# Paired score chunks in a differential-attention block: one 1024-wide mask add and exp in place of two 512-wide ones

## What was changed

Two adjoining PSUM banks become one tensor of 1024 columns; two such pairs replace the four rotating score banks. `ztmp` becomes two buffers of 1024 columns and `PT` three. A step has one mask add (the mask is read twice through a broadcast) and one exp, each over both chunks; each of the four matmuls after it reads a half of the wide `PT`. The order of the program is otherwise as it was.

```diff
-        banks = [es.enter_context(nc.psum_tensor("pb%d" % i, [128, 512], F32)) for i in range(8)]
+        pp = [es.enter_context(nc.psum_tensor("pp%d" % i, [128, 1024], F32)) for i in range(2)]
+        banks = [pp[i // 2][:, (i % 2) * 512:(i % 2 + 1) * 512] for i in range(4)]
+        banks += [es.enter_context(nc.psum_tensor("pb%d" % i, [128, 512], F32)) for i in range(4, 8)]
...
-            PTs = [sb("PT%d" % i, [128, TS], BF16, ka) for i in range(6)]
+            PT2s = [sb("PT%d" % i, [128, 2 * TS], BF16, ka) for i in range(3)]
...
-            ztmp = [sb("ztmp%d" % i, [128, TS], F32, ka) for i in range(2)]
+            ztmp = [sb("ztmp%d" % i, [128, 2 * TS], F32, ka) for i in range(2)]
...
                         for c in range(2):
-                            bk, bkB = nextbank()
-                            MM(bk[:, :], KT[64 * c:64 * c + 64, hh, kt * 128:(kt + 1) * 128], QT[64 * c:64 * c + 64, hh, :],
-                               True, True, [KTB[kt // 4], QTb], [bkB], signal=(c == 1))
...
+                            bi = 2 * p + c
+                            MM(banks[bi][:, :], KT[64 * c:64 * c + 64, hh, kt * 128:(kt + 1) * 128], QT[64 * c:64 * c + 64, hh, :],
+                               True, True, [KTB[kt // 4], QTb], [bankB[bi]], signal=(c == 1))
...
-                                TT(dve, ztmp[zi][:], bk[:, :], masks[:, mi, :], ALU.add, [bkB, masksB], [ztB[zi]])
-                                src, srcB = ztmp[zi], ztB[zi]
-                            ACT(pt[:, :], src[:, :], AF.Exp, [srcB, btabB], [ptB], bias=btab[:, col:col + 1], scale=0.125)
...
+                            TT(dve, ztmp[zi][:, :].rearrange("p (c q) -> p c q", c=2), pp[p][:, :].rearrange("p (c q) -> p c q", c=2),
+                               masks[:, mi, :].unsqueeze(1).broadcast_to([128, 2, TS]), ALU.add, pB + [masksB], [ztB[zi]])
+                            ACT(pt2[:, :], ztmp[zi][:, :], AF.Exp, [ztB[zi], btabB], [pt2B], bias=btab[:, col:col + 1], scale=0.125)
+                        else:
+                            ACT(pt2[:, :], pp[p][:, :], AF.Exp, pB + [btabB], [pt2B], bias=btab[:, col:col + 1], scale=0.125)
...
+                        pts = [(pt2[:, 0:TS], pt2B), (pt2[:, TS:2 * TS], pt2B)]
                         for c in range(2):
                             pt, ptB = pts[c]
...
                             MM(Ob[:, :], Vt[:, kt, hh, 0:128], pt[:, :], kt == 0, kt == nkt - 1, [ptB, VB[kt // 4]], [ObB], signal=False)
                             MM(Lb[:, :], onesb[:, :], pt[:, :], kt == 0, kt == nkt - 1, [ptB, onesB], [LbB], signal=True)
```

More of the change, by code:

```diff
@@ L210, in barrier @@
                         e.wait(Ev(b.sem, b.semcnt))
-        rot = {"i8": 0, "i4": 0}
+        rot = {"i8": 0, "i4": 0, "pp": 0}
         inflight = set()
@@ L429, in build_program @@
             wkvB, wqB = DB("wkv"), DB("wq")
-            PTB = [Buf("PT%d" % i) for i in range(6)]
+            PT2B = [Buf("PT%d" % i) for i in range(3)]
             masksB, btabB, rowaB = DB("masks"), DB("btab"), DB("rowa")
@@ L495, in emit_qk @@
                         hh, kt = steps[idx]
-                        pair = []
-                        for c in range(2):
-                            bk, bkB = nextbank()
-                            MM(bk[:, :], KT[64 * c:64 * c + 64, hh, kt * 128:(kt + 1) * 128], QT[64 * c:64 * c + 64, hh, :],
-                               True, True, [KTB[kt // 4], QTb], [bkB], signal=(c == 1))
-                            pair.append((bk, bkB))
-                            inflight.add(banks.index(bk))
-                        sbanks[idx] = pair
+                        p = None
+                        for _ in range(2):
+                            cand = rot["pp"] % 2
+                            rot["pp"] += 1
+                            if 2 * cand not in inflight and 2 * cand + 1 not in inflight:
+                                p = cand
+                                break
+                        assert p is not None
+                        for c in range(2):
+                            bi = 2 * p + c
+                            MM(banks[bi][:, :], KT[64 * c:64 * c + 64, hh, kt * 128:(kt + 1) * 128], QT[64 * c:64 * c + 64, hh, :],
+                               True, True, [KTB[kt // 4], QTb], [bankB[bi]], signal=(c == 1))
+                            inflight.add(bi)
+                        sbanks[idx] = p
                     emit_qk(0)
@@ L509, in build_program @@
                         h = 2 * hp + hh
-                        pair = sbanks.pop(idx)
+                        p = sbanks.pop(idx)
+                        pB = [bankB[2 * p], bankB[2 * p + 1]]
                         col = bias_col(h, j, kt)
[L512 to L526, removed]
-                                TT(dve, ztmp[zi][:], bk[:, :], masks[:, mi, :], ALU.add, [bkB, masksB], [ztB[zi]])
-                                src, srcB = ztmp[zi], ztB[zi]
-                            ACT(pt[:, :], src[:, :], AF.Exp, [srcB, btabB], [ptB], bias=btab[:, col:col + 1], scale=0.125)
-                            pts.append((pt, ptB))
-                            inflight.discard(banks.index(bk))
@@ new lines, in build_program @@
+                        pi = pcnt["pt"] % 3
+                        pcnt["pt"] += 1
+                        pt2, pt2B = PT2s[pi], PT2B[pi]
+                        mi = None
+                        if kt >= 8 * j:
+                            mi = (kt - 8 * j) + (9 if h == 0 else 0)
+                        elif h == 0:
+                            mi = 8
+                        if mi is not None:
+                            zi = pcnt["zt"] % 2
+                            pcnt["zt"] += 1
+                            TT(dve, ztmp[zi][:, :].rearrange("p (c q) -> p c q", c=2), pp[p][:, :].rearrange("p (c q) -> p c q", c=2),
[3 more added lines that the diff above has]
+                            ACT(pt2[:, :], pp[p][:, :], AF.Exp, pB + [btabB], [pt2B], bias=btab[:, col:col + 1], scale=0.125)
@@ L532, in build_program @@
+                        inflight.discard(2 * p)
+                        inflight.discard(2 * p + 1)
+                        pts = [(pt2[:, 0:TS], pt2B), (pt2[:, TS:2 * TS], pt2B)]
                         for c in range(2):
```

## The computation

```python
s  = einsum("bhcqd,bhcsd->bhcqs", q, k) * 64**-0.5 - slope[h] * (q_pos - k_pos)
s  = where(k_pos <= q_pos, s, -inf)
pr = softmax(s, axis=-1)
a  = pr[:, :, 0] - lam * pr[:, :, 1]
o  = rms_norm(einsum("bhqs,bhsv->bhqv", a, v)) * (1 - lambda_init)
# around it: layer_norm, gated conv branch, merge, W_o, LN1, squared-ReLU MLP, LN2
```

## Where the time went without the edit

| what | value |
|---|---|
| time, two runs | 6049.18 and 6196.46 us, median 6122.82 us |
| profiled execution, its own time | 6048.38 us |
| span of that execution, slowest core | 6046.6 us |
| busy: PE, DVE, ACT | 4268.2, 2699.9, 2629.6 us |
| exp straight from PSUM, 128x512 | 1344, mean 684 ns |
| mask add, 128x512 | 960, mean 688 ns |
| exp after the mask add, 128x512 | 960, mean 714 ns |
| chain that ended last | PE 47%, DVE 22%, ACT 14%, issue 9%, DMA 5% |
| mean granted TensorE clock, core 0 | 0.843 |

### Profiler output for the unedited kernel

The page is one execution under the profiler, slowest core; times in us unless marked ns, Lnnn a source line. Parts: engine busy times, 40 slices in busy tenths (PEclk is TensorE's granted clock), DMA queues, the critical chain, the costliest instruction groups (busy, mean ns, idle before and its releaser), DMA issues.

```text
span 6046.6 us, 69175 instructions; the slowest of 8 cores (6029.6 to 6046.6 us)
## 1 busy us (share of the span) xinstructions
PE 4268.2 (71%) x19776; PEld 1682.1 (28%) x19776; DVE 2699.9 (45%) x4219; ACT 2629.6 (43%) x3859; POOL 175.4 (3%) x252
## 2 busy tenths in 40 slices
PE   3655667678766656778786777777959677777857
PEld 2331112122124311222221333333424233333323
DVE  3555554644635545332212435444453535444452
ACT  2444566567664445767785222313132222313131
POOL 1100000000000000000000000000000000000000
PEclk8777888889987778889897888888979888888978
DMA  7432311100012200000001231323323232323322
GB/s 157 118 96 46 56 38 33 39 14 18 1 42 98 98 28 15 15 15 15 1 1 56 81 130 70 127 94 112 116 91 140 87 137 77 115 92 120 111 95 108
DMA packets 137452, 438.79 MB, mean 73 GB/s; under 512 B 34816, under 2 KB 67840, under 8 KB 114048
## 3 DMA queue, kind: packets, MB, share of 16 engines
q1 hardware_dynamic: 78000, 384.56, 18.1%
q0 software_dynamic: 59088, 49.81, 4.9%
HBM read 450.58 MB, written 49.81 MB: 83 GB/s over the span
## 4 chain that ended last, share of the span: by engine, by line
PE 47%; DVE 22%; ACT 14%; issue 9%; DMA 5%; POOL 2%; DVEq 1%; ACTq 0%; SPq 0%; POOLq 0%
PE pb L226 47%; ACT t_PT L237 5%; DVE t_ztmp L248 3%; ACT t_xhb L237 3%; DMA t_xt<-xo 3%; ACT t_hT L237 2%; DVE t_hT L244 2%; DVE t_Y L248 2%; DVE t_trec L541 2%; DVE t_trec L543 2%; DVE t_stq L371 2%; DVE t_stq L370 2%; DVE t_stt L338 1%; DVE t_stt L337 1%; ACT t_h1T L237 1%
## 5 line engine op out<-in xcount | busy, mean ns | idle before, releaser
L248 DVE TENSOR_TENSOR t_ztmp<-pb,t_masks 128x512 f32<-128x512 f32 x960 | 622.9, 688 | 1084.7 <-PE pb L226 831.1
L226 PE MATMUL pb<-t_PT,t_Vt 128*128 128x512 bf16 x2304 | 910.3, 395 | 204.2 <-ACT t_PT L237 194.3
L226 PE MATMUL pb<-t_PT,t_onesb 128*128 128x512 bf16 x2304 | 904.5, 393 | 0.0
L237 ACT ACTIVATE t_PT<-pb,t_btab 128x512 bf16<-128x512 f32 x1344 | 847.0, 684 | 61.3 <-PE pb L226 44.6
L237 ACT ACTIVATE t_PT<-t_ztmp,t_btab 128x512 bf16<-128x512 f32 x960 | 643.1, 714 | 244.3 <-DVE t_ztmp L248 218.6
L226 PE MATMUL pb<-t_identb,t_xhb 128*128 128x128 bf16 x2048 | 250.0, 278 | 590.5 <-ACT t_xhb L237 504.2
L226 PE MATMUL pb<-t_h1T,t_ring 128*128 128x512 bf16 x2048 | 459.8, 388 | 91.7 <-ACT t_h1T L237 91.5
L226 PE MATMUL pb<-t_ring,t_big 128*128 128x512 bf16 x2048 | 461.0, 389 | 71.6 <-DMA t_ring<-s_ff 71.6
L237 ACT ACTIVATE t_ftmp<-pb 128x512 bf16<-128x512 f32 (+1 forms) x400 | 236.1, 596 | 591.7 <-PE pb L226 467.1
L226 PE MATMUL pb<-t_QT,t_KT 64*128 64x512 bf16 x2304 | 472.0, 405 | 9.8 <-ACT t_QT L258 9.8
L226 PEld LDWEIGHTS pb<-t_PT,t_Vt 128*128 128x128 bf16 x2304 | 223.5, 97 | 874.5 <-issue 870.9
(11 more groups left out here) (120 smaller groups left out, 3971.4 us busy)
## 6 DMA issues: line engine op xcount, KB each, us to landing
t_ring<-s_ff SPq DMA_DIRECT2D x128, 1024.0 KB, 5.2
t_xt<-xf SPq DMA_DIRECT2D x128, 512.0 KB, 5.0
t_xt<-xo SPq DMA_DIRECT2D x128, 512.0 KB, 5.0
t_ring<-s_mix SPq DMA_DIRECT2D x64, 768.0 KB, 4.3
s_ff<-w_ff POOLq DMA_DIRECT2D x16, 1024.0 KB, 8.9
t_ring<-s_glu SPq DMA_DIRECT2D x16, 1024.0 KB, 5.2
t_ring<-s_wo SPq DMA_DIRECT2D x16, 1024.0 KB, 4.8
t_ring<-s_pg SPq DMA_DIRECT2D x16, 1024.0 KB, 4.9
```

What stands on the lines that cost most here:

```text
L226: pe.op(reads, writes, lambda: nc.tensor.matmul(out, lhsT=lhsT, rhs=rhs, start=start, stop=stop, skip_group_check=skip), signal)
L237: act.op(reads, writes, lambda: nc.scalar.activation(out=out, in_=in_, func=func, **kw))
L248: eng.op(reads, writes, lambda: e.tensor_tensor(out=out, in0=in0, in1=in1, op=op))
```

## Measured

The kernel now needs 4.2% more time.

The change makes the kernel slower: the ratio of its time to the time before is 1.0423, with a 95% interval of 1.0322 to 1.0524. The medians of all executions are 6407.5 us after (12 runs, 6285.29 to 6563.12) and 6183.65 us before (10 runs, 6041.15 to 6328.38).

What follows compares the result with a forecast made beforehand. The prediction took TensorE to bound unmasked steps and, after the change, a two-step loop of waits to bound masked ones. It summed 6048 + 211 - 10 = 6249 us and predicted 6250 us, range 6140 to 6370.

Steps and rivals of the forecast that it cites:

- masked steps get slower: Masked steps: V matmuls wait for the whole exp; the two-step loop takes 4.45 us, 0.44 more a step, 211 us.
- unmasked steps gain a little: Unmasked steps: TensorE shows no wait and stays, ScalarE gets slack; gain 0.02 us a step, about 10 us.
- The strongest way to the other side: Unmasked steps fall to 1.23 us, saving 47 us, and masked steps keep 1.78 us: about 6000 us.

## Review

### Why the prediction was right on the masked steps and wrong on the others

The main cause of the slowdown is that one wide instruction ends the overlap of the two chunks inside a loop of waits, which with two pairs of score banks and TensorE's program order spans two steps: exp, V matmuls, next scores, mask add (in masked steps), exp. Two masked steps took 4.32 us in place of 3.54, and two unmasked ones 2.76 in place of 2.58. When only TensorE's order was altered, so that this loop spanned three steps, the kernel with the same wide instructions took 5924 us, where the changed one takes about 6286 and the one before 6048.

- That masked steps get slower was forecast, by this very loop, and is shown. The forecast had 4.45 us for two steps and 211 us in all. The trace has 4.32, mainly since the wide exp took 1.148 us, not 1.23; with the masked steps alone fused the kernel lost 189 us. So this term was 22 us too large.
- That unmasked steps gain a little ("ScalarE gets slack, but TensorE stays") is the step that failed. The forecast gave it 0.02 us a step and put about 10 us into the sum (672 steps make it 13). With the unmasked steps alone fused the kernel took 6111 us, 63 us more than before. The same loop runs through these steps without the add: 1.11 us of exp, 0.15 to the V matmuls, 0.96 to the next scores, 0.54 to the next exp, 2.76 us for two steps or 1.38 each, above TensorE's own 1.29. The prediction wrote this loop down for masked steps and did not do so for the others, whose engines looked full. ScalarE did get slack, and TensorE now waits for it.
- In sum the forecast was 201 us more than 6048, and 238 were measured from there. The two errors, 22 us too much and 73 too little, partly hid each other, and the two halves of the change cost 14 us less together (238) than apart (252).
- The base of the sum was the shorter of the two times known beforehand, 6049.18 and 6196.46 us. Nothing was put into the sum or the range for the longer one, and no reason was given. The forecast of 6250 us therefore goes with 6286 us; the median of all executions after the change, 6407.5 us, goes with a median of 6183.65 before it.
- The strongest way to the other side was that the wider buffers let the masked loop keep 1.78 us and that TensorE's gaps in unmasked steps are waits for exps, so that these steps fall to 1.23. Both halves were wrong, by 0.38 and 0.15 us a step. The gaps are not waits for exps: with scores two steps ahead ScalarE waited 0.18 us before each exp, and these steps still took 1.29 us.

The Trainium skill, on the page "ScalarE: Activation LUTs", section "What ACT_TABLE_LOAD costs", puts an activation with a bias column at about 280 ns plus 0.833 ns for each element of a row; an estimate from that is 707 ns for 512 and 1133 ns for 1024. The traces agree within 25 ns: 684 and 1112 ns from PSUM, 714 and 1148 ns from `ztmp`. So the wide exps were as cheap as the Trainium skill has them, and the time still rose.

The Trainium skill, on the page "Perfetto Trace Analysis", section "Optimizing Scalar/DVE Operations", says that larger operations can help if the engine is saturated, and: "If Scalar/Vector aren't saturated, but are causing bubbles on other engines, breaking up instructions may allow work to be completed sooner." These runs bear out the second half: TensorE's wait for exps ahead of V matmuls is 194.3 us with narrow instructions and 459.5 us with wide ones.

### What to carry to other kernels

Before two short instructions are fused, write down each loop of waits that runs through them, in the engines' program order, and divide its length by the number of steps that it spans; do so for every kind of step, those with full engines too. Here the fused instructions were cheaper for their engines and longer for the loop, so the loop needed more steps in flight: against the narrow instructions in the same order they cost 238 us with scores one step ahead (6048 to 6286) and gained 77 us with scores two steps ahead (6001 to 5924), with the same buffers in both.

### What the runs showed that was not expected

Whether fusing pays or costs hung on TensorE's order alone: the order was worth 47 us with narrow instructions (6048 to 6001) and 361 us with wide ones (6286 to 5924 us). And an unmasked step whose two engines each looked full in the trace, at 1.29 to 1.30 us, could not take an exp that is shorter for ScalarE: its first V matmul now waits for 1112 ns of exp and not for 684, and two steps became 2.76 us long in place of 2.58.
